# VectorE forms the low parts of the FFN weights in fewer, larger operations

**Profiler page.** How to read it: one execution, slowest core, us unless ns; L and a number is a source line. 1 busy time by engine, 2 the same in 40 slices (tenths; PEclk the granted TensorE clock), 3 DMA queues, 4 the chain that set the end, 5 groups by cost and what they waited for, 6 DMA issues and landing times.

```text
span 398.0 us, 4506 instructions; the slowest of 8 cores (391.6 to 398.0 us)
## 1 busy us (share of the span) xinstructions
PE 358.2 (90%) x1652; PEld 284.6 (71%) x1652; DVE 321.3 (81%) x503; ACT 201.2 (51%) x312; POOL 7.5 (2%) x16
## 2 busy tenths in 40 slices
PE   3346989999999999899999999989989999899991
PEld 1315568888888888688888887865578887788880
DVE  0557874793949985978899998989789998999896
ACT  2105374543443634433633656378379676777630
POOL 0000000000000000000000020000000000000011
PEclk9986999999999999999999999999999999999997
DMA  7999999899999999999999999998999999979931
GB/s 209 310 305 339 293 328 349 290 294 313 321 338 339 319 328 330 328 323 296 312 318 283 338 327 310 336 311 277 286 325 341 341 338 328 347 273 323 337 119 54
DMA packets 14343, 121.10 MB, mean 304 GB/s; under 512 B 1457, under 2 KB 2481, under 8 KB 6258
## 3 DMA queue, kind: packets, MB, share of 16 engines
q1 hardware_dynamic: 13634, 118.33, 90.9%
q0 software_dynamic: 688, 2.49, 2.2%
HBM read 120.29 MB, written 0.52 MB: 304 GB/s over the span
## 4 chain that ended last, share of the span: by engine, by line
PE 63%; DMA 18%; DVE 10%; issue 3%; SPq 2%; ACT 2%; POOL 1%; POOLq 0%; DVEq 0%; ACTq 0%
DMA raw<-up 15%; PE ps L453 13%; PE ps L455 13%; PE ps L454 12%; PE ps L494 6%; PE ps L495 6%; PE ps L496 6%; DMA w_raw<-down 3%; PE ps L629 3%; DVE low L346 1%; PE ps L479 1%; DVE piece L960 1%; PE ps L651 1%; SPq L376 1%; DVE stats L1036 1%
## 5 line engine op out<-in xcount | busy, mean ns | idle before, releaser
L453 PE MATMUL ps<-high,u_hi 128*128 128x512 f32 (+1 forms) x296 | 119.2, 403 | 12.9 <-DVE low L346 11.0
L346 DVE TENSOR_TENSOR low<-raw,high 128x1024 fp32r<-128x1024 f32 (+1 forms) x100 | 115.3, 1198 | 11.7 <-ACT high L728 11.4
L455 PE MATMUL ps<-high,u_lo 128*128 128x512 f32 (+1 forms) x296 | 115.6, 390 | 0.0
L454 PE MATMUL ps<-low,u_hi 128*128 128x512 f32 (+1 forms) x296 | 115.3, 390 | 0.0
L728 ACT ACTIVATE high<-raw 128x1024 fp32r<-128x1024 f32 (+1 forms) x100 | 97.5, 1036 | 6.5 <-DMA raw<-up 5.5
L960 DVE SCALAR_TENSOR_TENSOR piece<-piece,c_row 128x1024 f32<-128x1024 f32 x72 | 84.9, 1220 | 15.7 <-DMA piece<-ada 15.6
L453 PEld LDWEIGHTS ps<-high,u_hi 128*128 128x128 f32 x296 | 56.1, 190 | 27.3 <-DVE low L346 12.5
L455 PEld LDWEIGHTS ps<-high,u_lo 128*128 128x128 f32 x296 | 56.0, 189 | 11.9
L454 PEld LDWEIGHTS ps<-low,u_hi 128*128 128x128 f32 x296 | 56.2, 190 | 10.4
L938 DVE TENSOR_TENSOR w_lo<-w_raw,w_hi 128x1024 fp32r<-128x1024 f32 x40 | 47.1, 1220 | 15.7 <-ACT w_hi L738 15.6
L494 PE MATMUL ps<-w_hi,gt_hi 128*128 128x512 f32 (+1 forms) x154 | 56.2, 365 | 1.5 <-DVE gt_lo L947 1.4
(11 more groups left out here) (115 smaller groups left out, 243.4 us busy)
## 6 DMA issues: line engine op xcount, KB each, us to landing
raw<-up SPq DMA_DIRECT2D x22, 2048.0 KB, 16.1
piece<-ada SPq DMA_DIRECT2D x17, 2048.0 KB, 15.6
w_raw<-down SPq DMA_DIRECT2D x20, 1024.0 KB, 10.5
raw<-w_in SPq DMA_DIRECT2D x2, 2048.0 KB, 18.3
raw<-w_out SPq DMA_DIRECT2D x2, 2048.0 KB, 15.4
piece<-ada SPq DMA_DIRECT2D x4, 512.0 KB, 34.7
piece<-down SPq DMA_DIRECT2D x2, 1024.0 KB, 12.8
h<-x_rows SPq DMA_DIRECT2D x2, 512.0 KB, 12.4
```

The source lines that it names most:

```text
L346: eng.tensor_tensor(low[s][:, k, 0:n], raw[s][:, k, 0:n], high[w % HIGH][:, k, 0:n].bitcast(f32), ALU.subtract).then_inc(low_ok, 1)
L453: pe.matmul(out, x_h, high[hs][:, k, 0:n], start=(k == 0), stop=False)
L454: pe.matmul(out, x_h, low[ls][:, k, 0:n], start=False, stop=False)
L455: mm = pe.matmul(out, x_l, high[hs][:, k, 0:n], start=False, stop=(k == last))
```

**Timings so far.**

| what | before |
|---|---|
| time, median of 3 (us) | 397.83 |
| lowest, highest (us) | 397.82, 427.3 |
| profiled execution, its own time (us) | 399.95 |
| its span, slowest core (us) | 398.0 |
| spans of the eight cores (us) | 391.6 to 398.0 |
| TensorE busy (us, share) | 358.2, 90% |
| VectorE busy | 321.3, 81%, 503 instructions |
| ScalarE busy | 201.2, 51% |
| DMA moved | 121.10 MB, mean 304 GB/s |

**Reference program.**

```python
mods = silu(c) @ w_ada + b_ada                 # 9 vectors: sh1, sc1, gt1, ... gt3
u = modulate(h, sh1, sc1)
f = swiglu(u, ffn1_w1, ffn1_w3, ffn1_w2)       # (silu(u @ w1) * (u @ w3)) @ w2
h = layer_norm(ALPHA * h + 0.5 * (1.0 + gt1) * f, ln1_g, ln1_b)
u = modulate(h, sh2, sc2)
z = u @ w_in + b_in                            # q, k, v and the pooling input
a = sliding_window_attention(rope(q), rope(k), v, attn_sinks)
m = multiscale_pool(p, w_pool, pool_scale)
h = layer_norm(ALPHA * h + (1.0 + gt2) * (concat(a, m) @ w_out + b_out), ln2_g, ln2_b)
u = modulate(h, sh3, sc3)                      # and the second FFN, as the first
```

**Change tried.** For panels 2 to 10 of the first FFN and all panels of the second, `low_part` takes two quarters in one operation of 128x2048 where a call covers at least two; a call for three quarters gives one large and one small operation. The wait is for the high part of the last quarter taken, and `low_ok` rises by two when the operation ends. `w2_low` takes both halves of a w2 block in one operation, waits for both high halves, and raises `w2l_ok` by two. The panels of the projection and panels 0 and 1 stay as they were.

```diff
         def low_part(eng, w, q0, q1):
 
             s = SLOT[PLACE["w", w]]
-            for q in range(q0, q1):
-                eng.wait_ge(high_ok, tick(w, q))
-                k, n = slice(2 * q, 2 * q + 2), width(w)
+            while q0 < q1:
+                by = 2 if q1 - q0 >= 2 and FIRST <= w and w not in Z_COLS else 1
+                eng.wait_ge(high_ok, tick(w, q0 + by - 1))
+                k, n = slice(2 * q0, 2 * (q0 + by)), width(w)
                 eng.tensor_tensor(low[s][:, k, 0:n], raw[s][:, k, 0:n], high[w % HIGH][:, k, 0:n].bitcast(f32),
-                                  ALU.subtract).then_inc(low_ok, 1)
+                                  ALU.subtract).then_inc(low_ok, by)
+                q0 += by
...
-            def w2_low(v, j0, j1):
-                for j in range(j0, j1):
-                    dve.wait_ge(w2h_ok, 2 * v + j + 1)
-                    dve.tensor_tensor(w2_lo_of(v)[:, j], w2_raw_of(v)[:, j], w2_hi[v % 2][:, j].bitcast(f32), ALU.subtract).then_inc(w2l_ok, 1)
+            def w2_low(v):
+                dve.wait_ge(w2h_ok, 2 * v + 2)
+                dve.tensor_tensor(w2_lo_of(v), w2_raw_of(v)[:, :, :], w2_hi[v % 2][:, :, :].bitcast(f32), ALU.subtract).then_inc(w2l_ok, 2)
```

More of the change, by code:

```diff
@@ L299, in w2_lo_of @@
         def w2_lo_of(v):
-            return last_low[:, 2 * LAST_W2.index(v):2 * LAST_W2.index(v) + 2] if v in LAST_W2 else w2_lo[v % 2]
+            return last_low[:, 2 * LAST_W2.index(v):2 * LAST_W2.index(v) + 2] if v in LAST_W2 else w2_lo[v % 2][:, :, :]
         def step(e):
@@ L1072, in _ @@
             gate_product(1)
-            w2_low(0, 0, 2)
+            w2_low(0)
             gated_low(0)
@@ L1079, in _ @@
             gated_low(2)
-            w2_low(1, 0, 2)
+            w2_low(1)
             gated_low(3)
@@ L1099, in _ @@
                 if i == FIRST:
-                    w2_low(i, 0, 2)
+                    w2_low(i)
                 gated_low(2 * i + 1)
-                w2_low(i + 1, 0, 2)
+                w2_low(i + 1)
             e = E2 - 4
@@ L1112, in _ @@
             gate_product(e + 1)
-            w2_low(BLOCKS - 1, 0, 2)
+            w2_low(BLOCKS - 1)
             gated_low(e + 1)
@@ L1231, in _ @@
                 if i < BLOCKS - 1:
-                    w2_low(BLOCKS + i, 0, 2)
+                    w2_low(BLOCKS + i)
                 if i == BLOCKS - 2:
-                    w2_low(BLOCKS + i + 1, 0, 2)
+                    w2_low(BLOCKS + i + 1)
                 more("C", i, 0)
```

**Forecast.** It took TensorE as nearly full in both FFNs, VectorE also in the second. 397.8 + 0.9 + 1.6 - 0.5 = 399.8 us, taken as 399.3 because late arrivals differ between cores; range 396.5 to 402.0.

**After the run.** The kernel now needs 1.2% more time.

| what | before | after |
|---|---|---|
| time, median (us) | 398.13 (of 4) | 410.96 (of 4) |
| lowest, highest (us) | 397.82, 427.3 | 401.88, 444.2 |
| ratio after / before, 95% interval | | 1.0124 (1.0094 to 1.0153) |
| profiled execution, its own time (us) | 399.95 | 401.88 |
| its span, slowest core (us) | 398.0 | 399.9 |

The medians hold executions in which some cores had a lower granted TensorE clock; the ratio leaves these out (397.82, 397.83 and 398.44 us before, 401.88 and 402.2 us after). The kernel became slower by 1.24%, which is 4.9 us (3.7 to 6.1).

The account below looks back on a forecast made before the run.

Parts of the forecast that it names:

- TensorE's work is untouched and it is nearly full, so VectorE's own savings pay only where TensorE waits for it: Both FFNs: TensorE busy 30.00 of 30 us and 19.48 of 20; VectorE's 3.7 us saved is nearly all off the path.
- One operation of 128x2048 takes 2296 ns, 0.06 us less than the pair: VectorE's merged subtraction: 1220 + 1076 = 2296 ns, against 2.36 us for two overlapping small ones.
- 0.5 us are won in the second FFN: Second FFN: of about 3.7 us that VectorE gets back, no more than 0.5 us shortens the kernel.
- A w2 block that arrives late costs 0.9 us more: Near 344 us: the merged subtraction waits about 1 us for the second high half, less 0.06, delaying gt_lo and TensorE.
- The panel awaited near 160 us costs 1.6 us: TensorE gets the awaited quarter about 1.15 us later; the pair before it, waiting for ScalarE, adds 0.45 us.
- What is added is delay where a freshly loaded weight is awaited.: Losses only at late-arriving weights: 0.9 us near 344 us and 1.6 us near 160 us, on an engine without slack afterwards.

**Why the kernel became slower, and the prediction missed it.**

The change took 1.24% more time (1.0094 to 1.0153), 4.9 us. The forecast was 1.5 us more, 399.3 us with a range to 402.0; 1.0124 times 397.8 is 402.8.

The merged operations saved VectorE time that TensorE had no use for, and made TensorE, which is nearly full, wait in two ways.

**The main cause, about half of the loss, is that the third quarter of a panel is released together with the fourth.** In the first FFN VectorE makes these two just ahead of TensorE: their first operation ended 0.45 us before TensorE got there. Merged, the third comes 1.07 us later (2.29 less 1.22), so TensorE stops for 0.43 us, five times on every core. In 160 us of the first FFN TensorE issued 11.9 matmuls fewer (mean of eight cores), at 0.219 us each 2.6 us. With this one wait moved alone, TensorE holding the third quarter back until the fourth was ready while VectorE worked as before, 10.9 matmuls were lost, and cores at equal clock took 2.6 us longer (2.8 us where the clock was full to the end).

**The second part is late starts in the second FFN.** A merged operation waits for both of ScalarE's high parts, and what stands behind it in VectorE's queue waits too. In the first step VectorE waited 1.54 us instead of 0.53, and TensorE, which had no idle there before, stood idle for 0.75 us at 300 us on all eight cores. With the panels alone merged it was the same, 0.82 us; with the ten merges taken back that TensorE was seen to wait for, this panel's among them, 0.4 us of it were left, now behind the merged w2 block, which waits 0.55 us for its second high half. Near 380 us VectorE's product `gated`, which TensorE transposes next, starts 0.92 us after its input is ready instead of 0.03, and TensorE is idle for 0.4 us on all eight cores; with the panels alone merged two cores at full clock showed none of this. With only the w2 blocks merged, cores at full clock took 2.4 us longer (eight cores against ten of the same series), and on cores whose clock was 0.81 in the second FFN nothing of it was seen.

Together the places that are common to all cores make 2.6 + 0.86 + 0.55, about 4.0 of the 4.9 us. The rest is not settled. Late w2 blocks may be part of it: their path from landing to the subtraction behind was 0.9 us longer, but TensorE's idle time behind them was smaller in the trace after, 4.2 us summed over the eight cores, than in the one before, 7.5 us. The whole second part is not divided between w2 and the panels, as the two overlap: panels alone cost 4.2 us at full clock and w2 alone 2.4, and the whole change 4.8.

The steps of the prediction, one by one:

- *TensorE's work is untouched and it is nearly full, so VectorE's own savings pay only where TensorE waits for it.* Right, and it decides the case: VectorE got 4.9 us of busy time back and nothing came of it.
- *One operation of 128x2048 takes 2296 ns, 0.06 us less than the pair.* Right: 2287 ns against 2.36 us. The Trainium skill, page "VectorE: DVE Perf Modes", section on the TRN2 errata, gives (N + 151) / 0.96 ns for an fp32 `tensor_tensor` add, which makes an estimate of 2291 ns for the subtraction here; the trace agrees. The same section says that many small tiles pay a fixed latency each; in this trace part of it is hidden already, as a pair took 2.36 us and not 2 x 1.22, and so the merge saved 0.07 us and not the 0.16 us that one estimates from that formula.
- *0.5 us are won in the second FFN.* Not seen. VectorE's spare time became waiting for ScalarE (11.4 to 18.1 us for panels), and this FFN got slower.
- *A w2 block that arrives late costs 0.9 us more.* It is the only loss that the forecast gives to the w2 merges. The mechanism and the size of the one block show on the slowest core, 4.73 us from landing to the end of the subtraction behind it, 3.82 before. As the whole price of the w2 merges 0.9 us was too little: alone they cost 2.4 us at full clock, and the waits at 300 and 380 us that they help to make were not in the sum.
- *The panel awaited near 160 us costs 1.6 us.* There are longer waits at this place after, 1.59 us on one core and 0.99 us on another, against 0.70 us before where it waited, but they come and go with DMA, and other cores show only the 0.19 us of the short waits. The size is not shown.
- *"What is added is delay where a freshly loaded weight is awaited."* **This step failed.** It looked only at the places where the trace of before shows TensorE waiting. Five more in the first FFN had less slack than the 1.07 us by which a release was moved, which cost 2.6 us where the forecast had nothing, and two in the second FFN were reached through VectorE's queue. A list of waits shows a place with 0.45 us of slack no differently from one with ten. The rows for it were there: the end of the first of two operations, and the start of the matmul that reads it.

**What to carry to other kernels.**

Merging two operations saves one's fixed cost on the engine that runs them, here 0.07 us, and moves two edges by a whole small operation: the first half is ready 1.07 us later, and it can start only when the second half's input is there. So where the consumer is the full engine, take each place where it follows closely, subtract the end of the first piece from the start of its reader, and merge only where that slack is larger than the piece. Then follow the producer's queue, since a late start is passed on to what stands behind it. Here taking ten of 61 merges back gave TensorE its count in the first FFN again, but with the 51 left the kernel still took 0.9 us (three executions) to 2.0 us (54 cores at full clock) more than before. Count the consumer's instructions in a stretch rather than its idle time: of 0.43 us lost at a stop only 0.19 were shown as idle.

**What the runs showed of the hardware that was not expected.**

- Two VectorE operations in a row overlap: 128x1024 in fp32 takes 1.22 us, two take 2.36 us, one twice as large 2.29 us.
- In the experiments many cores had a granted clock of 1.00 up to about 295 us and of 0.81 from there on, after a stage (220 to 295 us) in which TensorE was busy for 71 of 75 us. In 300 to 320 us such a core issued 91 matmuls against 108 at full clock, and showed no idle. The waits of the second FFN are not seen there: a slower TensorE comes later to what VectorE delivers. A comparison on such cores therefore hid the cost of the w2 merges: next to nothing at 0.93, 2.4 us at full clock.
- A core's span moved with this: the kernel before took a median of 405.1 us on cores at 0.93, and 392.7 us on cores with the full clock in the same series of executions.
